# Second half of u spread between the gv tiles, gMLP scratch in half of x's room, gate values fetched eight pairs ahead, x brought back in steps

## The diff under test

The weight plan becomes u0, gv0, gv1, u1 in place of u0, u1, gv0, gv1. Only the first 16 u groups run ahead of gv; the other 16 are put between gv tiles 0 to 7, two behind each. The gMLP scratch now fits in the lower half of x's room (5 gv buffers instead of 6, 2 normalised buffers instead of 3, constants loaded in three parts, statistics and masked weights elsewhere). The upper half holds 16 gate buffers instead of 8, so that eight pairs are fetched ahead instead of four. x chunks 0 to 3 are loaded behind pairs 6, 12, 18 and 24 of ab, each also after that pair's merge; chunks 4 to 7 after all merges. Before, chunks 0 to 5 waited only for the end of gv, and 6 and 7 for all merges.

```diff
--- before.py
+++ after.py
@@ -333,10 +333,7 @@
             order += [("att", 0), ("att", 1), ("gate", 0)]
         else:
             order += [("att", 2 * i), ("att", 2 * i + 1), ("gate", i)]
-    for i in range(2):
-        order.append(("u", i))
-    for i in range(2):
-        order.append(("gv", i))
+    order += [("u", 0), ("gv", 0), ("gv", 1), ("u", 1)]
     for i in range(4):
         order.append(("ab", i))
     for i in range(2):
@@ -470,6 +467,8 @@
         EBd = EB2[:, :, 0:128]
         EBs = EB2[:, :, 128:256]
         lamw = calloc(F32, 16)
+        lnc = calloc(F32, 16)
+        stb_aps = [calloc(F32, 64) for _ in range(2)]
         so = ARENA - 4096
         cC = view(so, F32, 264)
         ebrow = view(so + 1056, BF16, 384)
@@ -1168,40 +1167,51 @@
         dead = rots_out(Eb, qfb, sqb, qnb, qsb, pnb, odb, onb, rcb, ssb) + [t for q in busy for l in q.values() for t in l]
         z_all = [z_tok[(c, T)] for c in range(16) for T in range(NT)]
         u_tok = {}
-        Ub = Rot([0, 1, 2, 3])
-        for i in range(2):
+        Gb, Fb = Rot([0, 1, 2, 3]), Rot([4, 5, 6, 7])
+        u_rd = {0: [], 1: []}
+
+        def u_group(i, T, cc):
             slot, lt = w_get(("u", i))
             w = slot[:, 0:4096].rearrange("p (k n) -> p k n", k=8)
-            u_rd = []
-            for T in range(NT):
-                tsl = slice(T * TB, (T + 1) * TB)
-                for cc in range(4):
-                    c = 4 * i + cc
-                    _, ub, _ = Ub.next()
-                    tu = mm_group(psum[:, ub, :], [(w[:, kc, cc * 128:(cc + 1) * 128], hT[:, kc, tsl]) for kc in range(8)], [lt] + h_tok1[T], ub)
-                    u_rd.append(tu)
-                    hread[T].append(tu)
-                    ta = B.op("act", lambda e, c=c, ub=ub, tsl=tsl: e.activation(gu[:, c, tsl], psum[:, ub, :], AF.Gelu), deps=[tu] + z_all + t_eb)
-                    bank_rd[ub].append(ta)
-                    u_tok[(c, T)] = ta
-            w_release(("u", i), u_rd)
+            tsl = slice(T * TB, (T + 1) * TB)
+            c = 4 * i + cc
+            _, ub, _ = Gb.next()
+            tu = mm_group(psum[:, ub, :], [(w[:, kc, cc * 128:(cc + 1) * 128], hT[:, kc, tsl]) for kc in range(8)], [lt] + h_tok1[T], ub)
+            u_rd[i].append(tu)
+            hread[T].append(tu)
+            ta = B.op("act", lambda e, c=c, ub=ub, tsl=tsl: e.activation(gu[:, c, tsl], psum[:, ub, :], AF.Gelu), deps=[tu] + z_all + t_eb)
+            bank_rd[ub].append(ta)
+            u_tok[(c, T)] = ta
+            if len(u_rd[i]) == 16:
+                w_release(("u", i), u_rd[i])
+
+        for T in range(NT):
+            for cc in range(4):
+                u_group(0, T, cc)
 
         po[0] = X_OFF
-        cBs = palloc(F32, NB)
-        wTm = palloc(BF16, 1024).rearrange("p (g t) -> p g t", g=8)
-        gfb = Rot([palloc(F32, 1024) for _ in range(6)], dead)
-        vnb = Rot([palloc(BF16, 1024) for _ in range(3)], dead)
+        bs_bc = palloc(F32, 1024)
+        raw_off = po[0]
+        gfb = Rot([palloc(F32, 1024) for _ in range(5)], dead)
+        vnb = Rot([palloc(BF16, 1024) for _ in range(2)], dead)
         tmpb = Rot([palloc(F32, TB) for _ in range(2)], dead)
-        stb = Rot([palloc(F32, 64) for _ in range(2)], dead)
-        assert po[0] <= X_OFF + 6 * 4 * S, po[0]
-        s_cb = B.new_sem("cB")
-        t_cB = B.dma("sp", cBs[:], cB_d, s_cb, deps=dead)
-        tri = cBs[:, B_TRI:B_TRI + 128]
-        wst = cBs[:, B_WST:B_WST + 1024].rearrange("p (g t) -> p g t", g=8)
-        lng_c = cBs[:, B_LNG:B_LNG + 8]
-        lnb_c = cBs[:, B_LNB:B_LNB + 8]
-        bs_bc = cBs[:, B_BS:B_BS + 1024]
-        t_w = [B.op("dve", lambda e, g=g: e.tensor_tensor(wTm[:, g, :], wst[:, g, :], tri, ALU.mult), deps=[t_cB] + dead) for g in range(8)]
+        assert po[0] <= X_OFF + 4 * 4 * S, po[0]
+        raw = view(raw_off, F32, 1152)
+        wTm = view(U_OFF + 32768, BF16, 1024).rearrange("p (g t) -> p g t", g=8)
+        stb = Rot(stb_aps)
+        s_cb = [B.new_sem("cB") for _ in range(3)]
+        t_raw = B.dma("sp", raw[:], cB_d[:, 0:1152], s_cb[0], deps=dead)
+        t_ln = B.dma("sp", lnc[:], cB_d[:, B_LNG:B_LNG + 16], s_cb[1], deps=t_cl)
+        t_bs = B.dma("sp", bs_bc[:], cB_d[:, B_BS:B_BS + 1024], s_cb[2], deps=dead)
+        t_cB = t_ln
+        tri = raw[:, B_TRI:B_TRI + 128]
+        wst = raw[:, B_WST:B_WST + 1024].rearrange("p (g t) -> p g t", g=8)
+        lng_c = lnc[:, 0:8]
+        lnb_c = lnc[:, 8:16]
+        t_w = [B.op("dve", lambda e, g=g: e.tensor_tensor(wTm[:, g, :], wst[:, g, :], tri, ALU.mult), deps=[t_raw] + dead) for g in range(8)]
+        for k in range(2):
+            for t in t_w:
+                gfb.read(k, t)
         t_bg = []
         for half in range(2):
             trs = mm_group(psum[:, 6 + half, :], [(ones_b[:], wTm[:, 4 * half:4 * half + 4, :])], t_w + [t_const], 6 + half)
@@ -1209,13 +1219,12 @@
                 g = 4 * half + gg
                 t_bg.append(B.op("dve", lambda e, g=g, gg=gg, half=half: e.scalar_tensor_tensor(
                     bs_bc[:, g * 128:(g + 1) * 128], psum[:, 6 + half, gg * 128:(gg + 1) * 128], lnb_c[:, g:g + 1],
-                    bs_bc[:, g * 128:(g + 1) * 128], ALU.mult, ALU.add), deps=[trs, t_cB]))
+                    bs_bc[:, g * 128:(g + 1) * 128], ALU.mult, ALU.add), deps=[trs, t_ln, t_bs]))
             bank_rd[6 + half] += t_bg[-4:]
 
         slot0, lt0 = w_get(("gv", 0))
         slot1, lt1 = w_get(("gv", 1))
         wgv = [slot0[:, 0:4096].rearrange("p (k n) -> p k n", k=8), slot1[:, 0:4096].rearrange("p (k n) -> p k n", k=8)]
-        Gb, Fb = Rot([0, 1, 2, 3]), Rot([4, 5, 6, 7])
         gv_info = {}
         cur_st = [None]
         g_tok = [[] for _ in range(NT)]
@@ -1290,6 +1299,8 @@
         for tt in range(20):
             if tt < 16:
                 gv_A(tt)
+            for k in range(2 * tt, min(16, 2 * tt + 2)):
+                u_group(1, k // 4, k % 4)
             if tt == 15:
                 w_release(("gv", 0), gv_rd)
                 w_release(("gv", 1), gv_rd)
@@ -1307,9 +1318,9 @@
         def load_x(c, deps):
             x_back[c] = B.dma("sp", xT[:, c, :].rearrange("p (t q) -> p t q", t=NT), xs_v[c], s_xr[c], deps=deps)
 
-        gv_done = gv_all + rots_out(gfb, vnb, tmpb, stb)
-        zr = Rot([view(X_OFF + 6 * 4 * S + 2048 * k, F32, TB) for k in range(8)], dead)
-        s_zr = [B.new_sem("zr") for _ in range(8)]
+        gv_done = gv_all + rots_out(gfb, vnb, tmpb)
+        zr = Rot([view(X_OFF + 4 * 4 * S + 2048 * k, F32, TB) for k in range(16)], dead)
+        s_zr = [B.new_sem("zr") for _ in range(16)]
         ab = [(d, T) for i in range(4) for T in range(NT) for d in (2 * i, 2 * i + 1)]
         zq = []
 
@@ -1324,7 +1335,7 @@
                 r.append((k, za, t))
             zq.append(r)
 
-        for n in range(4):
+        for n in range(8):
             z_load(n)
         Yb = Rot([0, 1, 2, 3])
         m_tok = {}
@@ -1355,11 +1366,11 @@
             ts_all.append(ts)
             if d % 2 == 1 and T == NT - 1:
                 w_release(("ab", i), ab_w[i])
-            if n + 4 < len(ab):
-                z_load(n + 4)
-            if n % 4 == 1 and n // 4 < 6:
-                load_x(n // 4, gv_done)
-        for c in (6, 7):
+            if n + 8 < len(ab):
+                z_load(n + 8)
+            if n in (6, 12, 18, 24):
+                load_x(n // 6 - 1, gv_done + [ts])
+        for c in range(4, 8):
             load_x(c, ts_all)
```

## The computation

```python
h = modulate(rmsnorm(x), sh1, sc1)
proj = h @ w_in[l]                                  # q, k, v | u | gv | gates
gu = gelu(proj[..., COL_U:COL_GV])                  # width 1024
gv = gelu(proj[..., COL_GV:COL_GATE])               # width 1024
gates = sigmoid(proj[..., COL_GATE:])               # 2 x 1024
y_a = diff_attention(q, k, v, ...) @ w_a_proj[l]

# spatial_gating(gu, gv): chunks of 128 tokens, 8 groups of 128 channels
v = layernorm(gv, ln_g, ln_b)
w = tril(w_s)                                       # (G, 128, 128)
f = einsum('gts,bnsgc->bntgc', w, vc) + b_s
y_b = (gu * f) @ w_b_proj[l]

merged = gates[:, :, 0] * y_a + gates[:, :, 1] * y_b
x = x + g1 * (merged @ w_o[l])
```

## Where the time went without the edit

| | before |
|---|---|
| time, median of 3 runs | 2024.8 us (2023.7 to 2217.22) |
| profiled execution: its own time | 2028.38 us |
| its span, slowest core (8 cores: 2014.7 to 2026.7) | 2026.7 us |
| PE busy | 1826.9 us (90%) |
| DVE busy | 1141.2 us (56%) |
| ACT busy | 725.5 us (36%) |
| `arena<-wblob` 1024 KB loads, issue to landing | 11.2 us |
| `arena<-zgate` 256 KB loads, issue to landing | 10.7 us |
| `arena<-xspill` 1024 KB loads, issue to landing | 19.7 us |

### Profiler output for the unedited kernel

The page is one execution under the profiler, slowest core; times in us unless marked ns, Lnnn a source line. Parts: engine busy times, 40 slices in busy tenths (PEclk is TensorE's granted clock), DMA queues, the critical chain, the costliest instruction groups (busy, mean ns, idle before and its releaser), DMA issues.

```text
span 2026.7 us, 35755 instructions; the slowest of 8 cores (2014.7 to 2026.7 us)
## 1 busy us (share of the span) xinstructions
PE 1826.9 (90%) x12580; PEld 962.0 (47%) x12580; DVE 1141.2 (56%) x2066; ACT 725.5 (36%) x1194; POOL 333.6 (16%) x418
## 2 busy tenths in 40 slices
PE   3379999999977999999999999875996999999998
PEld 0134444444436766766676554432442444444443
DVE  0365666666674555555555522882545766666666
ACT  4321111111174555665666658631317211111110
POOL 0000000000005444354445310440000000000000
PEclk9989999999978999999999999987998999999999
DMA  9730443334462102103103234059851111122105
GB/s 232 123 67 0 75 82 53 53 53 74 89 180 65 48 34 64 54 28 69 49 30 62 59 77 82 10 111 203 182 120 32 31 33 32 32 43 51 32 1 167
DMA packets 47230, 145.80 MB, mean 72 GB/s; under 512 B 5032, under 2 KB 6224, under 8 KB 40016
## 3 DMA queue, kind: packets, MB, share of 16 engines
q0 software_dynamic: 8928, 74.45, 21.5%
q1 hardware_dynamic: 38128, 69.05, 12.0%
HBM read 184.37 MB, written 33.56 MB: 108 GB/s over the span
## 4 chain that ended last, share of the span: by engine, by line
PE 80%; DMA 8%; DVE 3%; ACT 3%; issue 3%; SPq 1%; POOL 1%; DVEq 0%; ACTq 0%; POOLq 0%
PE psum L526 68%; PE psum L1055 7%; PE psum L1004 4%; DMA arena<-zgate 3%; DMA arena<-wblob 2%; DMA xspill<-arena 1%; DMA arena<-xT 1%; SPq L180 1%; PE psum L920 1%; DVE arena L1282 1%; ACT arena L1017 1%; DVE arena L660 1%; POOL arena L1281 1%; ACT arena L667 1%; PE psum L1102 0%
## 5 line engine op out<-in xcount | busy, mean ns | idle before, releaser
L526 PE MATMUL psum<-arena 128*128 128x512 bf16 (+4 forms) x8868 | 1585.8, 336 | 170.6 <-DVE arena L1348 36.5
L526 PEld LDWEIGHTS psum<-arena 128*128 128x128 bf16 (+1 forms) x8868 | 774.9, 99 | 952.1 <-issue 264.2
L731 DVE SCALAR_TENSOR_TENSOR arena<-psum,arena 128x512 f32<-128x512 f32 x704 | 479.8, 743 | 2.3 <-PE psum L526 2.0
L707 ACT ACTIVATE arena<-psum 128x512 f32<-128x512 f32 x176 | 104.9, 597 | 774.4 <-PE psum L526 450.5
L1017 ACT ACTIVATE arena<-psum 128x1024 bf16<-128x1024 f32 (+1 forms) x288 | 273.3, 975 | 133.6 <-PE psum L1004 99.8
L710 DVE TENSOR_TENSOR arena<-arena,psum 128x512 bf16<-128x512 f32 x176 | 120.9, 688 | 336.2 <-PE psum L526 332.7
L180 POOL DMA_DIRECT2D arena<-wblob x62 | 33.9, 547 | 1165.7 <-PE psum L526 1158.1
L1055 PE MATMUL psum<-arena 128*128 128x129 bf16 x2176 | 169.9, 220 | 3.9 <-DVE arena L1074 2.3
L1055 PEld LDWEIGHTS psum<-arena 128*128 128x128 bf16 x2176 | 133.8, 97 | 39.5 <-issue 28.8
L1004 PE MATMUL psum<-arena 64*128 64x256 bf16 (+1 forms) x1152 | 105.6, 268 | 16.9 <-ACT arena L1087 8.2
L1030 DVE TENSOR_TENSOR arena<-arena 128x256 bf16<-128x256 bf16 (+1 forms) x184 | 74.9, 431 | 37.4 <-ACT arena L1017 28.8
(11 more groups left out here) (75 smaller groups left out, 740.2 us busy)
## 6 DMA issues: line engine op xcount, KB each, us to landing
arena<-wblob POOLq DMA_DIRECT2D x22, 1536.0 KB, 12.7
arena<-wblob POOLq DMA_DIRECT2D x32, 1024.0 KB, 11.2
zgate<-arena SPq DMA_DIRECT2D x64, 256.0 KB, 2.4
arena<-zgate SPq DMA_DIRECT2D x64, 256.0 KB, 10.7
arena<-xT SPq DMA_DIRECT2D x4, 2048.0 KB, 27.1
xspill<-arena SPq DMA_DIRECT2D x4, 2048.0 KB, 8.6
arena<-xspill SPq DMA_DIRECT2D x8, 1024.0 KB, 19.7
outT<-arena SPq DMA_DIRECT2D x32, 256.0 KB, 2.9
```

Of the source, the lines that this page charges most:

```text
L526: e.matmul(out_ap, l, r, start=s0, stop=s1),
L707: ta = B.op("act", lambda e, sap=sap, gb=gb: e.activation(sap[:], psum[:, gb, :], AF.Silu), deps=sdeps + [tg])
L731: tx = B.op("dve", lambda e, d=d, db=db, tsl=tsl: e.scalar_tensor_tensor(xT[:, d, tsl], psum[:, db, :], hg[:, d:d + 1], xT[:, d, tsl], ALU ...
```

## Expected

It took VectorE as the full engine while gv runs, then gate pieces queued behind six x loads as the limit; 24 + 8 - 12 - 3 = 17 us gained, so 2008 us, range 1993 to 2020 us.

## On the chip

The edit saved 0.64% of the run time.

| | before | after |
|---|---|---|
| median | 2024.07 us (5 runs) | 2011.71 us (5 runs, 2008.21 to 2012.4) |
| ratio to before, 95% interval | | 0.9936 [0.9921, 0.9952] |
| profiled execution: its own time | 2028.38 us | 2010.96 us |
| its span, slowest core | 2026.7 us (core 6) | 2009.3 us (core 2) |
| mean of the eight cores' spans | 2019.5 us | 2002.7 us |

The kernel became 0.64% faster, 13.0 us by the ratio, and the prediction's 2008 us was 3.7 us too low. The two profiled executions differ by more, 17.4 us, since that of before lay 4.3 us above its median.

What follows compares the result with a forecast made beforehand.

Steps and rivals of the forecast that it cites:

- The change removes this hole ... I take 24 us.: Start of ab: sixteen resident gate pieces and x one chunk at a time remove TensorE's wait, gaining 24 us.
- gv ends only about 8 us sooner.: End of gv: despite an earlier start, VectorE's remaining work lets gv end only about 8 us sooner.
- The early start: Start of gv: spreading u1 lets gv start about 28 us earlier.
- 56 + 53 us: Inside gv: first eight tiles paced by TensorE for 56 us, then VectorE's other 53 us of work.
- 80 us of VectorE work: All of gv: 16 tiles at 5.0 us each cost VectorE 80 us.
- Some 12 us of ab ran inside gv; that is lost.: gv's tail: some 12 us of ab that ran inside gv before is lost, as ab weights wait for gv's slot.
- 11 had been expected: End of gv: the first ab weights land about 11 us after gv's last matmul.
- About 3 us of new waits: In ab: DMA at a share of 0.85 and four added x chunks cost about 3 us of new waits.
- 24 + 8 - 12 - 3 = 17 us: Whole stretch: hole gain, earlier gv end, lost ab overlap and new waits sum to 17 us gained.

## Review

### Why the prediction came out right, and where its steps did not

**Main cause.** The matmuls of the ab stage (the a and b projections) waited for gate values fetched from HBM behind a burst of 1 MB x loads on the same queue: 36.5 us of waits, one of 24.4 us. Fetching eight pairs of gate pieces ahead instead of four, and sending four x chunks in that burst instead of six, takes the long wait away; 6.8 us of waits for gate values are left. With only the eight pairs kept of the change, together with the packed scratch that makes its room and the four instead of six early x chunks that the packing forces, the kernel took 2011.0 and 2011.8 us, as the full change's 2011.71 us. Taking the depth alone out of the full change cost about half of the gain (ratio 0.997 against 0.9936 [0.9921, 0.9952]), and sending four x chunks early instead of six into the old kernel gained about the other half (0.9965 [0.9935, 0.9995], the hole 16.8 us long). The split into halves is rough, since the intervals are as wide as the parts are far apart; that these two together carry the gain, without the steps and without the new order, is shown, for the packed scratch with four pairs ahead gained no more than the four early chunks alone.

**"The change removes this hole ... I take 24 us."** Right in size: the 24.4 us wait is gone, and TensorE is busy 25 of 25 us where it was busy 1.13. The reason was given as both the depth and x coming one chunk at a time, and the second half of that is wrong. With x in steps and four pairs ahead the old kernel gained only 0.2%, not clear of zero: the long wait broke into eleven shorter ones, of 26.1 us in all. With a burst of four x loads put back into the changed kernel the time stayed at 2011.67 us. Four pairs are 13.7 us of matmuls, and gate pieces took up to 22.1 us to land; eight are 27.3 us, more than any landing in the changed kernel (24.4 us) and just above the longest in any kernel with eight pairs (27.2 us, with the old order of u and gv put back). This sum leaves out what a piece waits before it is issued: in the kernel before, six x loads took 18.9 us to issue, and the piece behind them 16.45 us to land, and so the wait was longer than the slowest landing there (17.2 us) would give.

**"gv ends only about 8 us sooner."** This step failed. The last gv multiply began at 1356.9 us, against 1357.6 before. The early start came as forecast: gv's first statistics on VectorE began at 1223.7 us, 28.9 us sooner. But the step's own terms, 56 + 53 us from a start 28 us earlier, end at 81 us where 80 us of VectorE work had been put for the old order, so they do not give the 8 us; and gv took 105 us before (1252.6 to 1357.6 us), not 80. The part paced by TensorE took 65 us (gv's first Gelu at 1223.0 us, u's last at 1288.2), not 56, and the rest 69 us, not 53. The step took VectorE as full through gv's tail, and it wasn't: 15.69, 16.36 and 15.43 us of 20 between 1290 and 1350 us, where before it had 19.25, 17.06 and 19.75. From 1262 to 1480 us it idled 11.1 us for GpSimd's add ahead of the last gv multiply and 10.3 us for TensorE ahead of the first one, against 5.2 and 1.8 us before. A sum of one engine's work gives the earliest end, not the end.

**"Some 12 us of ab ran inside gv; that is lost."** About right. The first gate multiply moved from 1331.1 to 1342.5 us, and at 1325.4 us TensorE fell idle for 11.1 us: gv's large matmuls were done, the next ab weights were issued only at 1325.76 us and took 12.0 us to land (median of two loads; 11 had been expected), and the small matmul next in line waited for the normalising pass. With the old order of u and gv put back this wait was gone (the longest wait for the normalising pass was 4.3 us), and the time, 2014.89 us, was within the intervals the same: other waits took its place.

**"About 3 us of new waits" in ab.** Wrong in sign. The gate waits other than the hole were 12.1 us before (36.5 - 24.4) and 6.8 us after, so 5.3 us went; with the DMA engines at a share of 0.93 TensorE was busy all 25 us (1370 to 1395 us).

**The terms.** Predicted 24 + 8 - 12 - 3 = 17 us. In the traces: 24.4 + 5.3 gained in ab, and 12.3 us more waits in u and gv, where +8 - 12 = -4 had been expected; 17.4 us. So the 17 us came out by luck: two errors of 8 us cancelled, ab gaining more than forecast and u and gv losing more. The timed ratio gives 13.0 us, not 17.4: the profiled execution of before lay 4.3 us above its median. As a mean of the eight cores the waits fell by 15.0 us.

**A wait nobody had counted.** 5.1 of the 12.3 us are new waits for gv's Gelu (6.4 us against 1.3). In ScalarE's timeline after, each gate Sigmoid from 1219 to 1240 us stands alone and is followed by a switch back to Gelu:

```profile
1227.94 1.28 ACT L1358 ACT_TABLE_LOAD   x1
1229.23 0.63 ACT L1358 ACTIVATE arena<-arena 128x512 f32<-128x512 f32 x1
1229.88 1.28 ACT L1248 ACT_TABLE_LOAD   x1
1231.17 1.09 ACT L1248 ACTIVATE arena<-psum 128x512 f32<-128x512 f32 x2
1232.28 1.28 ACT L1358 ACT_TABLE_LOAD   x1
```

The cycle takes 4.34 us for two Gelus, while TensorE makes two groups in 3.61 us, so it waits 0.72 us each time, as its timeline shows (four waits of this kind make 3.6 of the 6.4 us, the first of them 1.42 us long; a fifth, 1.89 us at 1319.83 us, stands behind the normalising pass and a table load instead):

```profile
1231.91 3.61 PE L525 MATMUL psum<-arena 128*128 128x512 bf16 x16 [0.72 <-ACT arena L1248]
1236.25 3.61 PE L525 MATMUL psum<-arena 128*128 128x512 bf16 x16 [0.72 <-ACT arena L1248]
```

Before, three Gelus stood between two Sigmoids in that stretch, and TensorE waited 1.8 us in all for the Gelus of u and gv. The Trainium skill, "ScalarE activation tables: per-element evaluation and per-set limits", section "What a function is on this engine" ("Two functions in different sets are one ACT_TABLE_LOAD (1283 ns) apart"), agrees with the 1283 ns of every table load in this trace. That these waits come from the sigmoids' places was read from the timeline and not tested by a run of its own.

### What to carry to other kernels

A prefetch depth is a time: count the work that the resident buffers cover and hold it against the longest landing of the loads on that queue, not the median, in the stretch where other traffic shares it, and add what large loads ahead of them in the queue take to be issued. Here spreading the burst gained 0.2%, not clear of zero, while the cover (13.7 us) was shorter than the landing (22.1 us), and with 27.3 us of cover it made no difference whether the x loads came in steps or four together. When a reordering is priced by the fullest engine's work alone, take the result as a bound: here the chain between engines, and the weight slot that the new order takes away, decided what was left of it.

### What the runs showed of the hardware

- Gate pieces of 256 KB landed in 13.5 us in the median and 24.4 us at most while x chunks and weights moved beside them (1342 to 1475 us, changed kernel), and in 3.4 us at best.
- Of the six 1 MB loads that entered SyncE's queue together in the kernel before, single ones took up to 8.49 us to be issued and all six 18.9 us, and the gate loads were issued only behind them.
- The cores of one execution differ by as much as the whole effect: with the order of u and gv put back, spans ran from 1994.6 to 2013.4 us, and the metric takes the slowest. A gain in the mean of the cores need not show in full: x in steps alone lowered that mean by about 7 us (2017.1 to 2009.8 us, medians over the executions behind the ratio) and the time by about 4 us.
- The granted clock was 0.63 in the 25 us of the hole, in which TensorE worked 1.13 us, and 0.89 in the 25 us behind it, and 1.00 in both stretches after the change; it was 0.74 to 0.75 in gv's tail after the change, where TensorE did 22.5 us of work in 40.
